# A hybrid state-space and attention layer on 8 cores: GpSimd's long products and splits go to VectorE and ScalarE, the prologue is reordered

### What does this kernel compute?

```python
def hybrid_layer(x, p, past_k, past_v, conv_hist, h0, ...):
    h = rmsnorm(x, norm_mix_g)
    proj = h @ w_in                       # z | xBC | dt | q | k | v | gate_a | gate_b
...
    xpad = jnp.concatenate([conv_hist, xbc_raw], axis=1)
    xbc = jax.nn.silu(causal_depthwise_conv4(xpad, conv_w) + conv_b)
...
    y, h_last = ssd_scan(xs, dt, a_head, bm, cm, h0g)      # exact Mamba-2 recurrence, in chunks
    y = (y + d_skip * xs) * jax.nn.silu(z)
    y = y * lax.rsqrt(jnp.mean(y * y, axis=-1, keepdims=True) + EPS)    # per group
    branch_a = (y * mnorm_g) @ w_a
...
    o = sb_attention(q, k_all, v_all, past_k.shape[2])     # stick-breaking weights:
    # A[t,s] = sigmoid(z_ts) * prod_{s<j<t} (1 - sigmoid(z_tj)), s < t
    branch_b = o @ w_b
    merged = jax.nn.sigmoid(gate_a) * branch_a + jax.nn.sigmoid(gate_b) * branch_b
    x = x + merged @ w_out
    x = x + (silu(rmsnorm(x) @ w_gate) * (rmsnorm(x) @ w_up)) @ w_down
    return x + jax.nn.sigmoid(rmsnorm(x) @ w_ple_gate) * (p @ w_ple), ...
```

### What does the change do?

The squares of the input are all ScalarE's, their sums all VectorE's. The low parts of units 1 to 13 (`split_lo`), the product that ends the SiLU of B and x (`silu`) and the product of the attention weights (in `scan`) go to VectorE; for all but two of the convolution's tiles `silu` stands two slots behind the last tap. The first six blocks take six banks in place of four (`FIRST_BLOCKS`), and the later blocks banks 0 to 3 in turn; the sums of the rows go to bank 6 and the spread roots of all row blocks to bank 7. The sums and spreads of the rows stand later in the order, as do the events of dt. The input lies in three tensors, one for each row block, with the parts of one transfer contiguous.

```diff
@@ -165,19 +166,20 @@
         return 2 * BLOCK_AT[last_block(kind, i)] + 1
 
 
-    for rb, (s, r) in enumerate(((3, 5), (6, 9), (10, 13))):
+    for rb, (s, r) in enumerate(((7, 10), (13, 14), (15, 17))):
         put(s, ("sum", rb))
         put(r, ("spread", rb))
-    put(11, ("split", 1))
-    put(13, ("own_rows",))
-    put(start("x") + 5, ("dt",))
-    put(start("x") + 8, ("dt_turn",))
-    put(start("x") + 12, ("dt_sums",))
+    put(11, ("split", 1), ("split_lo", 1))
+    put(17, ("own_rows",))
+    put(start("x") + 8, ("dt",))
+    put(start("x") + 11, ("dt_turn",))
+    put(start("x") + 14, ("dt_sums",))
 
 
     for s, n in enumerate(SPLIT_UNITS):
         if s >= 2:
             before.setdefault(BLOCK_AT[SPLIT_UNITS[s - 1], 1], []).append(("split", s))
+            before.setdefault(BLOCK_AT[SPLIT_UNITS[s - 1], 2], []).append(("split_lo", s))
 
 
     for g in range(NG):
@@ -201,6 +203,7 @@
         for tap in range(TAPS):
             put(done + tap, ("tap", c, tap))
         put(done + TAPS - 1, ("conv", c))
+        put(done + (TAPS - 1 if c in (0, len(CONV_TILES) - 1) else TAPS + 1), ("silu", c))
     for half in range(2):
         put(end("C", half) + 2, ("convC", half))
 
@@ -241,7 +244,7 @@
     for ev in seq:
         out.append(ev)
         n = None
-        if ev[0] == "split":
+        if ev[0] == "split_lo":
             n = SPLIT_UNITS[ev[1]]
         elif ev[0] == "part":
             n = ev[1]
...
-        S.x_sq = [sb(f"x_in_sq{n}", [P, KT // 2, 512], at=here) for n in range(2)]
+        S.x_in = [sb(f"x_in{n}", [P, KT, c1 - c0], at=here) for n, (c0, c1) in enumerate(RBS)]
+        S.x_sq = sb("x_in_sq", [P, KT, RBS[0][1]], at=here)
...
@@ -543,7 +548,15 @@
 
 
 def acc_of(S, n, i):
-    return S.acc[BLOCK_AT[n, i] % 4]
+
+    m = BLOCK_AT[n, i]
+    return S.bank[m] if m < FIRST_BLOCKS else S.acc[(m - FIRST_BLOCKS) % 4]
+
+
+def x_rows_of(t, rb):
+
+    c0, c1 = RBS[rb]
+    return t[:, KT * c0:KT * c1].rearrange("p (k c) -> p k c", k=KT)
 
 
...
     def bank_free(n, i):
-        return block_read(S, BLOCKS[BLOCK_AT[n, i] - 4])
+        m = BLOCK_AT[n, i]
+        return block_read(S, BLOCKS[m - 4 if m >= FIRST_BLOCKS + 4 else m - FIRST_BLOCKS])
 
...
@@ -766,19 +780,21 @@
 
     def row_sums(rb):
 
-        pe.wait_ge(*S.add_dve.at(rb))
+        pe.wait_ge(*S.sq_added_in.at(rb))
         for c in RB_CHUNKS[rb]:
             m, at = chunk_rows(c), c * P - RBS[rb][0]
-            last = pe.matmul(S.bank[4][0:m, c:c + 1], S.sq_sum[1][:, at:at + m], S.ones[:, 0:1], start=True, stop=True)
+            last = pe.matmul(S.bank[6][0:m, c:c + 1], S.sq_sum[:, at:at + m], S.ones[:, 0:1], start=True, stop=True)
         last.then_inc(S.sum_done.sem, 1)
 
     def spread(rb):
 
         pe.wait_ge(*S.row_done.at(rb))
         pe.wait_ge(S.const_in, 32)
+        if rb:
+            pe.wait_ge(*S.rs_done.at(rb - 1))
         for c in RB_CHUNKS[rb]:
             m, at = chunk_rows(c), c * P - RBS[rb][0]
-            last = pe.transpose(S.bank[5 + rb][:, at:at + m], S.row_rstd[0:m, c:c + 1].to_broadcast([m, P]), S.tables[0:m, 0:m])
+            last = pe.transpose(S.bank[7][:, at:at + m], S.row_rstd[0:m, c:c + 1].to_broadcast([m, P]), S.tables[0:m, 0:m])
         last.then_inc(S.spread_done.sem, 1)
 
 
...
 
         if rb:
-            act.wait_ge(*S.add_dve.at(rb - 1))
-        act.activation(S.x_sq[1][:, :, 0:RBS[rb][1] - RBS[rb][0]], S.x_in[:, 4:, slice(*RBS[rb])], ACT.Square)\
-           .then_inc(S.sq_done.sem, 1)
+            act.wait_ge(*S.sq_added_in.at(rb - 1))
+        act.activation(S.x_sq[:, :, 0:RBS[rb][1] - RBS[rb][0]], S.x_in[rb][:, :, :], ACT.Square).then_inc(S.sq_done.sem, 1)
 
...
@@ -1248,20 +1264,19 @@
     for j in range(PARTS[0]):
         high_in(0, range(j * m, (j + 1) * m))
         split_first(j)
+    high_in(1)
     square_in(0)
-    high_in(1)
+    high_in(2)
     square_in(1)
     root_in(0)
-    high_in(2, range(KT // 2))
+    split(1)
     spread(0)
-    high_in(2, range(KT // 2, KT))
-    split(1)
+    square_in(2)
     root_in(1)
-    square_in(2)
     spread(1)
     root_in(2)
+    spread(2)
     step_weights()
-    spread(2)
     steps = {"block": block, "split": split, "conv": conv_sigmoid, "convC": conv_sigmoid_c, "dt_turn": softplus,
              "dt_sums": decays, "bt": b_rows, "cb": decay_exps, "ns": y_root, "z": sigmoids, "tr": weights_t,
              "norm": norm_root}
...
@@ -1279,20 +1294,23 @@
 
     def add_squares(rb):
 
-        n, sq = RBS[rb][1] - RBS[rb][0], S.x_sq[1]
+        n, sq = RBS[rb][1] - RBS[rb][0], S.x_sq
         dve.wait_ge(*S.sq_done.at(rb))
+        then(dve.tensor_tensor(sq[:, 0:4, 0:n], sq[:, 0:4, 0:n], sq[:, 4:8, 0:n], ALU.add))
+
+    def sum_squares(rb):
+
+        n, sq = RBS[rb][1] - RBS[rb][0], S.x_sq
         then(dve.tensor_tensor(sq[:, 0:2, 0:n], sq[:, 0:2, 0:n], sq[:, 2:4, 0:n], ALU.add))
         if rb:
             dve.wait_ge(*S.sum_done.at(rb - 1))
-        then(dve.tensor_tensor(S.sq_sum[1][:, 0:n], sq[:, 0, 0:n], sq[:, 1, 0:n], ALU.add))
-        dve.wait_ge(*S.add_pool.at(rb))
-        dve.tensor_tensor(S.sq_sum[1][:, 0:n], S.sq_sum[0][:, 0:n], S.sq_sum[1][:, 0:n], ALU.add).then_inc(S.add_dve.sem, 1)
+        dve.tensor_tensor(S.sq_sum[:, 0:n], sq[:, 0, 0:n], sq[:, 1, 0:n], ALU.add).then_inc(S.sq_added_in.sem, 1)
 
     def row_var(rb):
         dve.wait_ge(*S.sum_done.at(rb))
         for c in RB_CHUNKS[rb]:
             m = P if c < CHUNKS else TD
-            ins = dve.tensor_scalar(S.row_var[0:m, c:c + 1], S.bank[4][0:m, c:c + 1], 1.0 / D, EPS, ALU.mult, ALU.add)
+            ins = dve.tensor_scalar(S.row_var[0:m, c:c + 1], S.bank[6][0:m, c:c + 1], 1.0 / D, EPS, ALU.mult, ALU.add)
         ins.then_inc(S.var_done.sem, 1)
 
...
 
+
+    def split_lo(s):
+
+        dve.wait_ge(*S.hi_done.at(s))
+        hi, lo = [t[s % 2][:, :, :].rearrange("p k c -> p (k c)") for t in (S.w_hi, S.w_lo)]
+        dve.tensor_tensor(lo, S.raw[SPLIT_UNITS[s] % SLOTS][:, :], hi.bitcast(F32), ALU.subtract).then_inc(S.lo_done.sem, 1)
...
 
+    def silu(c):
+
+        dve.wait_ge(*S.sig_done.at(("conv", c)))
+        out = conv_out(S, c)
+        dve.tensor_tensor(out[:, :], out[:, :], S.xp[c % 2][:, HIST:], ALU.mult).then_inc(S.silu_done.sem, 1)
+
...
@@ -1603,6 +1633,9 @@
         keep = S.keep[n % 2][0:m, :]
         dve.tensor_tensor_scan(rev(left, c0, c0 + w), rev(keep, 0, w), rev(keep, 0, w), left[:, c0 + w:c0 + w + 1],
                                ALU.mult, ALU.bypass).then_inc(S.scan_done.sem, 1)
+        wgt = S.wgt[n % 4][0:m, 0:w]
+        dve.wait_ge(*S.scan_done.at(("z", u, e)))
+        dve.tensor_tensor(wgt, wgt, left[0:m, c0 + 1:c0 + w + 1], ALU.mult).then_inc(S.w_done.sem, 1)
 
     def attended(u):
 
...
@@ -1687,17 +1720,21 @@
     for j in range(PARTS[0]):
         low_in(0, range(j * m, (j + 1) * m))
         split_first(j)
+    low_in(1)
     add_squares(0)
-    low_in(1)
+    sum_squares(0)
+    low_in(2, range(KT // 2))
     row_var(0)
+    low_in(2, range(KT // 2, KT))
     row_rstd(0)
+    split_lo(1)
+    first_blocks(0)
     add_squares(1)
-    low_in(2, range(KT // 2))
-    first_blocks(0)
-    low_in(2, range(KT // 2, KT))
+    sum_squares(1)
+    add_squares(2)
     row_var(1)
     row_rstd(1)
-    add_squares(2)
+    sum_squares(2)
     first_blocks(1)
     row_var(2)
     row_rstd(2)
...
-    def add_squares(rb):
-
-        n, sq = RBS[rb][1] - RBS[rb][0], S.x_sq[0]
-        x = S.x_in[:, 0:4, slice(*RBS[rb])]
-        for s in S.x_in_done[rb][0:PARTS[rb] // 2]:
-            pool.wait_ge(s, 16)
-        if rb:
-            pool.wait_ge(*S.add_pool.at(rb - 1))
-        then(pool.tensor_tensor(sq[:, :, 0:n], x, x, ALU.mult))
-        then(pool.tensor_tensor(sq[:, 0:2, 0:n], sq[:, 0:2, 0:n], sq[:, 2:4, 0:n], ALU.add))
-        if rb:
-            pool.wait_ge(*S.add_dve.at(rb - 1))
-        pool.tensor_tensor(S.sq_sum[0][:, 0:n], sq[:, 0, 0:n], sq[:, 1, 0:n], ALU.add).then_inc(S.add_pool.sem, 1)
-
-    def split(s):
-
-        pool.wait_ge(*S.hi_done.at(s))
-        hi, lo = [t[s % 2][:, :, :].rearrange("p k c -> p (k c)") for t in (S.w_hi, S.w_lo)]
-        pool.tensor_tensor(lo, S.raw[SPLIT_UNITS[s] % SLOTS][:, :], hi.bitcast(F32), ALU.subtract).then_inc(S.lo_done.sem, 1)
-
     def conv(c):
         xp, at = S.xp[c % 2], conv_channel(c)
         pool.wait_ge(*S.read_v.at(last_of_tile(c)))
         pool.tensor_copy(S.tails[:, at, 0:HIST], xp[:, SEQ:SEQ + HIST])
         pool.tensor_copy(S.tails[:, at, HIST:], xp[:, CONV_IN - HIST:]).then_inc(S.tails_done.sem, 1)
-        pool.wait_ge(*S.sig_done.at(("conv", c)))
-        out = conv_out(S, c)
-        pool.tensor_tensor(out[:, :], out[:, :], xp[:, HIST:], ALU.mult).then_inc(S.silu_done.sem, 1)
 
     def conv_c(half):
         at = KT + NG + 2 * half
@@ -1767,7 +1782,7 @@
         pool.tensor_copy(S.tails[:, at:at + 2, HIST:], S.c_raw[:, :, C_IN - HIST:]).then_inc(S.tails_done.sem, 1)
         pool.wait_ge(*S.sig_done.at(("convC", half)))
```

(62 more changed lines are left out.)

### Where does the old version spend its time?

How to read it: one execution, slowest core, us unless ns; L and a number is a source line. 1 busy time by engine, 2 the same in 40 slices (tenths; PEclk the granted TensorE clock), 3 DMA queues, 4 the chain that set the end, 5 groups by cost and what they waited for, 6 DMA issues and landing times.

```text
span 836.2 us, 14763 instructions; the slowest of 8 cores (830.2 to 836.2 us)
## 1 busy us (share of the span) xinstructions
PE 766.9 (92%) x5580; PEld 716.0 (86%) x5580; DVE 307.4 (37%) x557; ACT 199.6 (24%) x345; POOL 212.6 (25%) x176
## 2 busy tenths in 40 slices
PE   2789879989999799989989998999999999999995
PEld 2788868978999789878978996898899999999984
DVE  5957877566756632142033004202301121110024
ACT  5321242231231302342234224213400020000002
POOL 4424242423251402152253206202300112110000
PEclk9989989998999999999999999999999999999998
DMA  8510211121231203111310311023457777777781
GB/s 230 194 54 17 101 54 46 56 71 63 66 100 51 64 14 117 65 51 38 115 63 3 101 66 51 9 94 101 152 204 264 267 271 259 271 262 239 247 274 40
DMA packets 23091, 100.47 MB, mean 120 GB/s; under 512 B 2480, under 2 KB 9584, under 8 KB 14064
## 3 DMA queue, kind: packets, MB, share of 16 engines
q1 hardware_dynamic: 23024, 99.54, 35.5%
HBM read 96.66 MB, written 2.87 MB: 119 GB/s over the span
## 4 chain that ended last, share of the span: by engine, by line
PE 68%; DVE 15%; issue 6%; ACT 4%; DMA 3%; POOL 2%; SPq 1%; DVEq 0%; ACTq 0%; POOLq 0%
PE bank L662 28%; PE bank L702 24%; PE bank L746 3%; PE bank L930 2%; PE bank L965 2%; DVE left L1604 2%; POOL weights L1805 2%; PE bank L983 2%; PE bank L868 1%; DMA w_raw<-w_down_units 1%; DVE conv_b L1443 1%; DVE decay_between L1484 1%; DVE conv_x L1443 1%; DVE h_lo L1314 1%; PE bank L991 1%
## 5 line engine op out<-in xcount | busy, mean ns | idle before, releaser
L662 PE MATMUL bank<-h_hi,w_hi 128*128 128x384 f32 (+1 forms) x480 | 170.8, 356 | 20.5 <-DVE w_lo L1373 16.5
L662 PE MATMUL bank<-h_lo,w_hi 128*128 128x384 f32 (+1 forms) x480 | 160.5, 334 | 0.0
L662 PE MATMUL bank<-h_hi,w_lo 128*128 128x384 f32 (+1 forms) x480 | 159.9, 333 | 0.0
L662 PEld LDWEIGHTS bank<-h_hi,w_hi 128*128 128x128 f32 x480 | 96.0, 200 | 29.8 <-issue 28.4
L702 PE MATMUL bank<-x_gained,w_raw 128*128 128x144 f32 x832 | 102.7, 286 | 0.0
L702 PEld LDWEIGHTS bank<-x_gained,w_raw 128*128 128x128 f32 x832 | 102.2, 190 | 0.0
L1604 DVE TENSOR_TENSOR_SCAN left<-keep,left 128x512 f32<-128x512 f32 x32 | 45.3, 1457 | 147.7 <-ACT weights L1226 147.6
L662 PEld LDWEIGHTS bank<-h_lo,w_hi 128*128 128x128 f32 x480 | 96.1, 200 | 0.6
L662 PEld LDWEIGHTS bank<-h_hi,w_lo 128*128 128x128 f32 x480 | 95.6, 199 | 0.0
L1805 POOL TENSOR_TENSOR weights<-weights,left 128x512 f32<-128x512 f32 x32 | 47.5, 1504 | 145.9 <-DVE left L1604 145.9
L662 PE MATMUL bank<-w_hi,h_hi 128*128 128x256 f32 (+1 forms) x288 | 81.6, 283 | 0.0
(11 more groups left out here) (242 smaller groups left out, 968.1 us busy)
## 6 DMA issues: line engine op xcount, KB each, us to landing
w_raw<-w_units SPq DMA_DIRECT2D x70, 1024.0 KB, 5.2
w_raw<-w_down_units SPq DMA_DIRECT2D x16, 704.0 KB, 4.7
k_cache<-k_cache_t SPq DMA_DIRECT2D x4, 512.0 KB, 3.6
v_cache_sb<-v_cache SPq DMA_DIRECT2D x4, 512.0 KB, 4.5
x_in<-x_t SPq DMA_DIRECT2D x4, 384.0 KB, 8.3
x_in<-x_t SPq DMA_DIRECT2D x2, 768.0 KB, 10.4
x_in<-x_t SPq DMA_DIRECT2D x2, 544.0 KB, 12.6
w_raw<-w_units SPq DMA_DIRECT2D x4, 256.0 KB, 8.1
```

The costliest lines, as they stand in the source:

```text
L662: last = pe.matmul(out, lhs, rhs, start=(start and m == 0), stop=(stop and m == len(pairs) - 1))
```

### How long did it take before?

| what | value |
|---|---|
| time, median of 2 runs (range) | 841.88 us (840.65 to 843.1) |
| profiled execution, its own time | 837.78 us |
| its span (slowest of 8 cores; all 830.2 to 836.2) | 836.2 us |
| mean granted TensorE clock of that core | 0.969 of full speed |
| TensorE busy | 766.9 us, 92% |
| VectorE busy | 307.4 us, 37% |
| ScalarE busy | 199.6 us, 24% |
| GpSimd busy | 212.6 us, 25% |
| GpSimd `w_lo` 128x2048 (L1752) | 13 of 4605 ns |
| GpSimd `weights` 128x512 (L1805) | 32 of 1504 ns |
| GpSimd `conv_x` 128x1043 (L1761) | 8 of 2437 ns |
| VectorE `left` 128x512 (L1604) | 32 of 1457 ns |
| chain of work that ended last | PE 68%, DVE 15%, issue 6%, ACT 4%, DMA 3%, POOL 2% |

### What happened to the run time?

Change in run time: -2.9%.

| what | before | after |
|---|---|---|
| time, median (range) | 839.23 us (835.51 to 852.28, 10 runs on the same chip) | 814.48 us (812.86 to 828.98, 11 runs) |
| ratio, 95% interval | | 0.9707 (0.9686 to 0.9728) |
| profiled execution, its own time | 837.78 us | 814.42 us |
| its span (slowest core) | 836.2 us | 812.9 us |
| mean granted TensorE clock of that core | 0.969 | 0.979 |

The account below looks back on a forecast made before the run. The prediction took VectorE as the limit after the third row block's roots. Gains of 8 us by 120 us, 2 us in the scan groups and 7 us in attention sum to 17 us, so 825 us, range 813 to 834.

Parts of the forecast that it names:

- The mechanism: Where the change acts first: GpSimd holds VectorE up; an h_lo pair takes 4.58 us, a 128x3 product 3.59 us.
- The first 120 us: Up to 120 us: about 8 us of the 14 us gained on TensorE in the prologue survive.
- TensorE's idles of 5.23 and 4.02 us: Prologue: TensorE's waits for w_lo and h_lo; most of these 9.3 us go without long GpSimd work.
- VectorE's first work behind the third row block's roots: End of the prologue: these reciprocal roots, behind which the convolutions wait, come perhaps 5 us earlier.
- TensorE's lead of 14 us: End of the prologue: TensorE gains 14 us from fewer idles, shorter half-speed matmuls and the third row block's own banks.
- The scan groups: Scan groups: plus 2 us, from shorter stalls against thirteen splits and eight products in VectorE's queue.
- Attention: Attention: TensorE waits 10.5 us for GpSimd's weights; the product on VectorE takes a third of the time, giving 7 us.
- The costs for VectorE: VectorE's queue: an addition of squares per row block, splits of 2.7 us each, and products enter.
- The 70 us of new work: Whole kernel: VectorE gets about 70 us more work.
- The way to the other side: Scan groups: VectorE becomes the bound, each split delays a PSUM reader by 2.7 us; 848 us; slower given 0.04.

### Why was the prediction right or wrong?

The prediction was 825 us, 17 us less than the 841.9 us known then, with a range from 813 to 834; the time, 814.5 us, lies at the range's fast end, with 24.6 us gained. Of the 10.5 us between the two times, 2.7 come from the kernel before, which took 839.2 us in ten executions, and the rest from a gain that was forecast too small. The main cause of the gain is that GpSimd's long instructions no longer hold VectorE's: with the splits of twelve weight units put back on GpSimd alone the kernel took 14.2 us more, and with the same splits there in pieces of 128x256 only 3.3 us more.

- **The mechanism was right, its reach was not.** The prediction took VectorE's stretched instructions for held ones. The traces show it: a product of three columns took 3.59 us and ended at 48.92 us, a split of GpSimd ended at 48.89 us; with the splits put back, a product of 0.69 us took 4.80 us beside a split of 5.06 us. But the prediction counted these holds in the first 120 us and, as stalls nearly made up by new work, in the scan groups, and not in attention. By the Trainium skill, page "SBUF — State Buffer", section "Who interferes with whom", the port pair that the two engines share is an exclusive lock, held for a whole instruction, and VectorE instructions with two SBUF inputs contend with a GpSimd instruction that reads SBUF. The traces agree: with the splits on GpSimd the weights' product (two inputs in SBUF) took 1078 ns in the mean and 693 without, `dx_end` (one input in PSUM) 417 and 418. By the same section of the Trainium skill, `tensor_scalar` can enter modes that take the pair when its operands meet their conditions. The traces fit that too: `decay_between`, a `tensor_scalar` on SBUF, took 842 ns with GpSimd's splits and 283 without.
- **The first 120 us: 8 us forecast, 8.2 us measured** on the slowest cores, 6.6 us by the medians. TensorE's idles of 5.23 and 4.02 us went, as forecast, and VectorE's first work behind the third row block's roots began 5.6 us earlier (3.6 by the medians; 5 forecast). The way to the sum was another: of TensorE's lead of 14 us, 8 were to survive. The lead was 18.9 us at the end of the first six blocks, and a wait of 12.37 us for VectorE at 60 us took all of it: behind it the same matmul ended at 79.5 us, before the change at 76.7 us. What reached the first scan group came through VectorE, so the agreement of the sum is partly luck. The six banks matter for it: with four banks, and the earlier sums of rows that they need, the kernel took 8.2 us more.
- **The scan groups: 2 us forecast, 5.1 us measured** (a lead of 8.2 us at their start, 13.3 us at their end; 3.8 us by the medians, as the slowest core before took longer there than six of the others). The prediction set thirteen splits and the SiLU products in VectorE's queue nearly even with the stalls. The stalls were the larger: `decay_between` alone went from 954 to 283 ns, 16 times, and in the kernel before it stood in the chain of waits in front of each group's first products.
- **Attention: 7 us forecast, 12.1 us measured. This is the step that failed in size.** The prediction gave TensorE's 10.5 us of waiting for the weights to the slow product on GpSimd alone. With that product alone put back on GpSimd, TensorE waited only 4.7 us and the kernel took 4.3 us more; the interval of this reaches zero, but attention took 4.3 to 4.6 us more on every core. The rest came from the splits, which held VectorE's scans and products: with them back on GpSimd and the product left on VectorE, TensorE waited 6.6 us for the weights and attention took 8.0 us more than after. With the same splits in short pieces attention took 280.5 us on six of the eight cores, as after.
- **The costs for VectorE were smaller than charged.** A split on VectorE takes 2.29 us, not the 2.7 us forecast from a quarter of it. The 70 us of new work came (13 splits, 29.7 us; 32 products of 128x512 for the weights, 22.2 us; 12 SiLU products, 15.3 us; together 67.2 us), but VectorE is busy only 28.5 us more, since holds, which the profile counts as busy, went. The way to the other side, in which VectorE becomes the bound of the scan groups and the kernel takes 848 us, shows only as a rise of TensorE's waits for `dx_end` from 7.4 to 11.7 us; with the splits back on GpSimd they were 7.9 us, and still the kernel was slower.

Put back one by one, the splits cost 14.2 us, the weights 4.3 and the SiLU products 2.1 us, the last two with intervals that reach zero; with all three put back 4.2 us of the 24.6 stay, which are the prologue's.

### What carries over to other kernels?

Don't price work on GpSimd by its own time and its own waiters alone: look for VectorE instructions in the trace that end when a GpSimd instruction ends, and add what waits behind them. Moving an elementwise instruction on SBUF from GpSimd to VectorE can pay even where VectorE is the busier engine, and where it has to stay, cutting it into short instructions gave back 10.9 of 14.2 us here, at a price of half as much time again on GpSimd. And when a bank is added, ask which small products of TensorE stand behind the large ones, and who waits for them: here TensorE's own lead of 18.9 us was lost in one wait, and what stayed came with the third row block's roots.

### What did the runs show of the hardware?

- The hold didn't depend on the size of the VectorE instruction: three columns waited 3.4 us, 512 columns 4.1 us, each until GpSimd's instruction was done. Instructions that read one input from PSUM took the same time with and without GpSimd's splits (`dx_end` 417 and 418 ns, the read of `xbc_raw` 554 and 554 ns).
- An instruction that runs already is not held: the scan that had begun 0.57 us before the split took its usual 1.28 us, and the hold fell on the next one. So which instruction looks slow depends on the order: in the kernel before it was the scan (1457 ns in the mean, 1281 after), with the splits put back the product behind it (1078 ns), while the scan took 1280.
- GpSimd is held too: the weights' product on it took 1504 ns in the mean in the kernel before and 1695 ns when VectorE had the splits. By itself one took 1.09 us, beside a scan that had begun 0.23 us before it 1.92 us, and beside a split on VectorE 3.14 us.
- In eight short pieces a subtraction of 2048 columns on GpSimd takes 7184 ns in place of 4720, and the same in one piece on VectorE 2286 ns.
